# Mixing slabs moved ahead of the last first projection, six weight slabs multiplied unsplit, and the input's squares added in pairs on GpSimd

### What is the reference?

```python
u = rmsnorm(h, norm_mix_g)
z = u @ w_in                      # 2048 -> q 1024 | k 256 | v 256 | xr 1024 | gr 1024
attn = sliding-window attention(q, k, v)          # 128 keys, sinks, relative bias
hr = rg_lru(causal_conv(xr)); rec = hr * gelu(gr) # recurrence over all positions
mixed = concat(rmsnorm(attn), rmsnorm(rec))
h = h + mixed @ w_out             # 2048 x 2048
hid = square(relu(rmsnorm(h) @ w_up))             # 2048 -> 8192
h = h + hid @ w_down              # 8192 -> 2048
y = rmsnorm(h)
```

### What does the change do?

1. The input's lower halves are stored in the input's own order, and on cores 1 to 7 GpSimd copies the own 64 columns of them to a place beside the upper halves; so each `xr` step has two pieces of lower halves where it had three.
2. The squares of two input tiles are added on GpSimd, and TensorE sums the pair in one step.
3. The gate branch's slabs come earlier, and four `att` slabs come before the last `xr`.
4. On cores 1 to 7 the last four `att` slabs and the first two `rec` slabs are not split: the raw slab is multiplied in float32.
5. The residual is loaded earlier, and its first two blocks are added before the last recurrence. The input comes in five pieces, the first slab is split ahead of the input, and the extra places join the ring at other slabs.

```diff
-BETWEEN = [["kv"] * 4, ["q"] * 4, ["q"] * 4, ["gr"] * 2, ["gr"] * 2, ["gr"] * 2, ["gr"] * 2, []]
+BETWEEN = [["kv"] * 4, ["q"] * 4, ["q"] * 4, ["gr"] * 3, ["gr"] * 3, ["gr"] * 2, ["att"] * 4, []]
...
-S_FROM_ATT = X_SLAB[5] + 2 + RING
+S_FROM_ATT = X_SLAB[6] + RING
+S_FROM_X = X_SLAB[7] + RING + 2
+S_FROM_REC = S_REC + RING + 2
...
-XG = 2
+X_PIECES = [(0, 2), (2, 4), (4, 8), (8, 12), (12, 16)]
...
-            self.low_moving = [(0, 0, t + own, t + own + m), (1, 0, t + own + m, 2 * t), (1, own0 - m, t, t + own)]
...
+        self.low0 = self.t if first else self.t + self.own
+        self.x_cols = self.low0 + self.t
+        self.joins = {S_FROM_ATT: RING} if first else {S_FROM_ATT: RING, S_FROM_X: RING + 1, S_FROM_REC: RING + 2, S_FROM_REC + 1: RING + 3}
...
+        self.whole = set() if first else set(ATT_SLABS[4:]) | {S_REC, S_REC + 1}
+        self.split = [s for s in range(SLABS) if s not in self.whole]
...
                     if n == 0:
-                        for k in range(k0, k0 + KS):
+                        for k in range(k0, k0 + KS, 2):
                             input_sums(k)
...
-                pe.wait_ge(x_squared, k + 1)
+                pe.wait_ge(x_added, k // 2 + 1)
...
+            def whole_rows(s, out, operand, start, stop):
+
+                pe.wait_ge(slab_landed[PLACE[s]], 16 * (TURN[s] + 1))
+                for j in range(KS):
+                    ins = nc.tensor.matmul(out[0:own, :], operand(j), w_raw[PLACE[s]][:, j * CB:(j + 1) * CB],
+                                           start=start and j == 0, stop=stop and j == KS - 1)
                 ins.then_inc(slab_used, 1)
...
                 if name == "kv":
+                    if not first:
+                        pe.wait_ge(own_copied, i + 1)
...
+            for k in range(0, KT, 2):
+                a, b = sq[k % SQ_RING][:, :], sq[(k + 1) % SQ_RING][:, :]
+                pool.wait_ge(x_squared, k + 2)
+                nc.gpsimd.tensor_tensor(a, a, b, ALU.add).then_inc(x_added, 1)
+            if not first:
+                for i in range(KT // KS):
+                    k = slice(KS * i, KS * (i + 1))
+                    pool.wait_ge(xlo_ready, KS * (i + 1))
+                    nc.gpsimd.tensor_copy(x2[:, k, T:LOW0], x2[:, k, LOW0 + OWN0:]).then_inc(own_copied, 1)
             group_sum(0)
             group_sum(1)
...
+                if n == 7:
+                    dve.wait_ge(r_ready, 1)
+                    dve.wait_ge(h_landed, 16)
+                    for j in range(2):
+                        dve.wait_ge(slab_used, ATT_SLABS[2 * j + 1] + 1)
+                        residual(j, G_ATT + j, "att")
```

More of the change, by code:

```diff
@@ L66 @@
 N_OUT = D_MODEL // CB
-S_ATT = len(ORDER)
-S_REC = S_ATT + N_OUT * HEADS // KS
+S_TAIL = len(ORDER)
+ATT_SLABS = [i for i, k in enumerate(ORDER) if k == "att"]
+ATT_SLABS += range(S_TAIL, S_TAIL + N_OUT * HEADS // KS - len(ATT_SLABS))
+S_REC = ATT_SLABS[-1] + 1
 S_UP = S_REC + N_OUT * NB // KS
@@ L112, in __init__ @@
         self.gate_cols = [(i, i * self.lt // n, (i + 1) * self.lt // n) for i in range(n)]
[L117 to L126, removed]
-            self.low_moving = [(0, 0, t + own, t + own + m), (1, 0, t + own + m, 2 * t), (1, own0 - m, t, t + own)]
[L128 to L134, removed]
+        self.low0 = self.t if first else self.t + self.own
+        self.x_cols = self.low0 + self.t
+        self.joins = {S_FROM_ATT: RING} if first else {S_FROM_ATT: RING, S_FROM_X: RING + 1, S_FROM_REC: RING + 2, S_FROM_REC + 1: RING + 3}
+        self.places = RING + len(self.joins)
         self.lead = HI_RING if first else 2
[L137 to L140, removed]
+        self.whole = set() if first else set(ATT_SLABS[4:]) | {S_REC, S_REC + 1}
+        self.split = [s for s in range(SLABS) if s not in self.whole]
+        self.hi = {s: i for i, s in enumerate(self.split)}
         self.place, self.before = [], []
@@ L180, in _groups @@
         out += [(name, slabs[i:i + per]) for i in range(0, len(slabs), per)]
-    for name, first, count, per in (("att", S_ATT, N_OUT, 2), ("rec", S_REC, N_OUT, 2), ("up", S_UP, N_UP, KT // KS),
+    out += [("att", ATT_SLABS[2 * i:2 * i + 2]) for i in range(N_OUT)]
+    for name, first, count, per in (("rec", S_REC, N_OUT, 2), ("up", S_UP, N_UP, KT // KS),
                                     ("down", S_DOWN, N_OUT, HT // KS)):
@@ L193, in ends @@
 def ends(s, name):
-    if s < S_ATT or s not in GROUP_OF:
+    if s not in GROUP_OF:
         return None
@@ L264, in hymba_core @@
     slab_landed = [sem(f"slab_landed{i}") for i in range(PLACES)]
-    x_landed = [sem(f"x_landed{i}") for i in range(KT // XG)]
+    x_landed = [sem(f"x_landed{i}") for i in range(len(X_PIECES))]
     par_landed, con_landed, rel_landed = sem("par_landed"), sem("con_landed"), sem("rel_landed")
@@ L381, in programs @@
             reg_sq = reg_t
-            assert T_BYTES + L_BYTES >= 4 * SLAB * 4
-            extra_at = [reg_t + i * SLAB * 4 for i in range(4)]
+            reg_h = reg_t
+            assert T_BYTES + L_BYTES >= 4 * SLAB * 4 and D_MODEL * 4 <= Q_BYTES
+            extra_at = [reg_t + SLAB * 4, reg_x] + [reg_t + i * SLAB * 4 for i in (2, 3)]
         more = part(tag, at, nc.sbuf_usable_end)
@@ L515, in slab_load @@
                     sp.wait_ge(kv_stored, 16 if first else 32)
-                    if first:
-                        sp.dma_start(h[0:own, :], x_own).then_inc(h_landed, 16)
-                elif s == R.s_from_rec:
+                    sp.dma_start(h[0:own, :], x_own[0:own, :]).then_inc(h_landed, 16)
+                elif s == S_FROM_X:
+                    sp.wait_ge(slab_used, X_SLAB[NB - 1] + 1)
+                elif s == S_FROM_REC:
                     sp.wait_ge(hs_ready, NB)
                 sp.dma_start(w_raw[PLACE[s]][:, :], weights[s]).then_inc(slab_landed[PLACE[s]], 16)
-            for i in range(KT // XG):
-                sp.dma_start(x_raw[:, XG * i:XG * (i + 1), T:2 * T], x_in[:, XG * i:XG * (i + 1), :]).then_inc(x_landed[i], 16)
+            for i, (k0, k1) in enumerate(X_PIECES):
+                sp.dma_start(x_raw[:, k0:k1, LOW0:], x_in[:, k0:k1, :]).then_inc(x_landed[i], 16)
             for s in range(1, S_START + 1):
@@ L602, in xr @@
                                 pe.wait_ge(xlo_ready, k + 1)
[L603 to L607, removed]
+                            for c in parts:
+                                for bank, t0, t1 in R.halves:
+                                    ins = nc.tensor.matmul(ps[:, bank, 0:t1 - t0], w[:, k * P:(k + 1) * P], x2[:, k, c + t0:c + t1],
+                                                           start=k == 0 and c == 0 and w is hi, stop=k == KT - 1 and w is lo)
                     if n == 0:
-                        for k in range(k0, k0 + KS):
+                        for k in range(k0, k0 + KS, 2):
                             input_sums(k)
@@ L656, in slab @@
                     bank_free(g)
+                if s in R.whole:
+                    pe.wait_ge(gained, 1 + (name == "rec"))
+                    whole_rows(s, out, lambda j: mix[name == "rec"][1][:, k0 + j, :], start, stop)
+                    return
                 if name == "kv":
+                    if not first:
+                        pe.wait_ge(own_copied, i + 1)
                     outs = [(ps[0:NPREV, 6, :], lambda j: prev_stationary(k0 + j)), (ps[:, 7, :], lambda j: x_stationary(k0 + j))]
@@ L692, in gates @@
                     pe.wait_ge(o_ready, 1)
-                if n == 6 and not first:
-                    pe.wait_ge(gel_squared, 1)
+                    if not first:
+                        pe.wait_ge(gel_squared, 1)
+                if n == 6:
+                    pe.wait_ge(var_ready, 2)
+                    if not first:
+                        pe.wait_ge(gel_squared, 2)
                 for gi in range(2):
@@ L829, in attention @@
                     weigh_values()
-                if n == 6 and not first:
-                    turn_gel(0)
+                    if not first:
+                        turn_gel(0)
+                if n == 6:
+                    pe.wait_ge(tanh_x, 6)
+                    mixed_sums(0, 5)
+                    if not first:
+                        turn_gel(1)
             for n in range(NB):
@@ L852, in spread_gain @@
                 ins.then_inc(gain_ready, 1)
-            for s in range(S_ATT, SLABS):
+            for s in range(S_TAIL, SLABS):
                 slab(s)
@@ L859, in tensor_program @@
                     gates(NB - 1)
-                if s == S_ATT:
+                if s == S_TAIL + 2 and first:
                     pe.wait_ge(xp_ready, NB)
[L863 to L868, removed]
                     turn_gel(0)
@@ L902, in high @@
             def high(s):
-                if s >= SLABS:
+                if s not in R.hi:
                     return
+                i = R.hi[s]
                 act.wait_ge(slab_landed[PLACE[s]], 16 * (TURN[s] + 1))
-                if s >= HI_RING:
```

(107 more changed lines are left out.)

142 lines of the change are left out of this document (55 added, 87 removed).

### What does the profiler show before the change?

How to read it: one execution, slowest core, us unless ns; L and a number is a source line. 1 busy time by engine, 2 the same in 40 slices (tenths; PEclk the granted TensorE clock), 3 DMA queues, 4 the chain that set the end, 5 groups by cost and what they waited for, 6 DMA issues and landing times.

```text
span 661.5 us, 6871 instructions; the slowest of 8 cores (630.7 to 661.5 us)
## 1 busy us (share of the span) xinstructions
PE 540.9 (82%) x2608; PEld 418.8 (63%) x2608; DVE 520.4 (79%) x474; ACT 439.6 (66%) x391; POOL 12.3 (2%) x12
## 2 busy tenths in 40 slices
PE   0999999999999966769989888777697776876763
PEld 0897979799989844548767655455464444644542
DVE  3866775777777799999999988787778777877874
ACT  3664555765786565769999867776756656656663
POOL 0000000000010005000000000000000000000000
PEclk9999889899999967898999999999979998999997
DMA  7929857943496469999999999999999999999991
GB/s 195 321 108 291 298 126 263 308 176 101 172 291 226 113 235 321 340 340 357 349 332 343 330 348 345 338 343 330 350 347 337 339 332 353 346 339 340 345 341 41
DMA packets 30657, 189.40 MB, mean 286 GB/s; under 512 B 3665, under 2 KB 6137, under 8 KB 8537
## 3 DMA queue, kind: packets, MB, share of 16 engines
q1 hardware_dynamic: 29674, 187.87, 83.7%
q10 hardware_dynamic: 944, 1.02, 0.6%
HBM read 187.42 MB, written 1.70 MB: 286 GB/s over the span
## 4 chain that ended last, share of the span: by engine, by line
DMA 37%; PE 32%; DVE 23%; ACT 4%; issue 3%; SPq 1%; DVEq 0%; ACTq 0%
DMA w_raw<-weights 35%; PE ps L605 16%; DVE w_lo L1179 13%; PE ps L631 9%; DVE r_w_lo L1179 4%; ACT w_hi L908 3%; PE ps L697 2%; PE ps L618 2%; DMA r_h<-x_own 1%; DVE r_h L1455 1%; SPq L1594 1%; DVE r_h L1456 1%; DMA r_x_raw<-x_rest 1%; DVE r_hid L1574 1%; PE ps L733 1%
## 5 line engine op out<-in xcount | busy, mean ns | idle before, releaser
L1179 DVE TENSOR_TENSOR w_lo<-w_raw,w_hi 128x2048 fp32r<-128x2048 f32 x130 | 294.4, 2288 | 47.6 <-ACT w_hi L908 46.8
L908 ACT ACTIVATE w_hi<-w_raw 128x2048 fp32r<-128x2048 f32 x130 | 246.7, 1911 | 77.8 <-DMA w_raw<-weights 62.0
L1179 DVE TENSOR_TENSOR r_w_lo<-r_w_raw,w_hi 128x2048 fp32r<-128x2048 f32 x42 | 95.5, 2289 | 16.0 <-ACT w_hi L908 16.0
L908 ACT ACTIVATE w_hi<-r_w_raw 128x2048 fp32r<-128x2048 f32 x42 | 80.2, 1912 | 27.6 <-DMA r_w_raw<-weights 23.6
L605 PE MATMUL ps<-r_x,w_hi 128*128 128x264 f32 (+2 forms) x640 | 82.6, 285 | 18.0 <-ACT w_hi L908 16.9
L605 PEld LDWEIGHTS ps<-r_x,w_hi 128*128 128x128 f32 x640 | 81.6, 195 | 19.0 <-ACT w_hi L908 16.9
L631 PE MATMUL ps<-w_lo,r_hid 128*128 128x512 f32 x176 | 54.8, 435 | 33.3 <-DVE w_lo L1179 33.1
L631 PE MATMUL ps<-w_hi,r_hid 128*128 128x512 f32 x256 | 74.6, 415 | 1.2 <-ACT w_hi L908 0.7
L631 PE MATMUL ps<-w_hi,r_u 128*128 128x512 f32 x256 | 73.0, 408 | 2.0 <-ACT w_hi L908 1.9
L631 PEld LDWEIGHTS ps<-w_lo,r_hid 128*128 128x128 f32 x176 | 32.4, 200 | 54.5 <-DVE w_lo L1179 49.0
L631 PE MATMUL ps<-w_lo,r_u 128*128 128x512 f32 x180 | 53.2, 419 | 15.8 <-DVE w_lo L1179 15.8
(11 more groups left out here) (177 smaller groups left out, 521.9 us busy)
## 6 DMA issues: line engine op xcount, KB each, us to landing
w_raw<-weights SPq DMA_DIRECT2D x130, 1024.0 KB, 21.3
r_w_raw<-weights SPq DMA_DIRECT2D x42, 1024.0 KB, 32.0
r_x_raw<-x_rest SPq DMA_DIRECT2D x8, 528.0 KB, 10.9
r_gate_w<-w_gates ACTq DMA_DIRECT2D x6, 128.0 KB, 6.9
gy_dram<-r_gy SPq DMA_DIRECT2D x1, 512.0 KB
r_h<-x_own SPq DMA_DIRECT2D x1, 512.0 KB, 9.0
r_bias_p<-gy_dram SPq DMA_DIRECT2D x8, 48.0 KB, 2.7
y<-r_h SPq DMA_DIRECT2D x1, 288.0 KB, 4.0
```

The source lines that it names most:

```text
L908: A(w_hi[s % HI_RING][:, :], w_raw[PLACE[s]][:, :], ACT.Copy).then_inc(hi_ready, 1)
L1179: v.tensor_tensor(w_lo[p][:, :], w_raw[p][:, :], w_hi[s % HI_RING][:, :].bitcast(F32), ALU.subtract).then_inc(lo_ready, 1)
```

### How long did it take before?

| | us |
|---|---|
| time, median of 3 (lowest to highest) | 666.83 (664.18 to 668.1) |
| the profiled execution's own time | 663.27 |
| its span, slowest core (core 4) | 661.5 |
| spans of the 8 cores | 630.7 to 661.5 |
| PE (TensorE matmul) busy | 540.9 |
| DVE (VectorE) busy | 520.4 |
| ACT (ScalarE) busy | 439.6 |
| POOL (GpSimd) busy | 12.3 |
| HBM read | 187.42 MB, mean 286 GB/s |

### What was expected?

The prediction took the weight stream to bound the kernel from about 260 us, and TensorE, then VectorE, to set the pace before. Gains of 3, 4 and 6 us summed to 13 us, giving 654 us, range 643 to 667 us.

### Faster or slower?

Run time went down by 1.0%.

| | before | changed |
|---|---|---|
| time, median of 4 | 666.44 us | 659.13 us |
| lowest to highest | 664.18 to 668.1 | 658.33 to 660.08 |
| the profiled execution's own time | 663.27 | 658.89 |
| its span, slowest core | 661.5 (core 4) | 657.1 (core 7) |
| PE busy | 540.9 | 532.8 |

The ratio is 0.990, 95% interval 0.9878 to 0.9922: the changed kernel is 1.0% faster, 7.3 us by the medians. The same file timed again, on another occasion, gave 0.9899 (0.9857 to 0.9941).

The account below looks back on a forecast made before the run.

Parts of the forecast that it names:

- That what shortens the time up to the full stream of weights shortens the whole.: Before about 260 us, ahead of the full weight stream: any time saved there was claimed to shorten the whole kernel.
- Sums of squares: Input's float32 sums, in a stretch where TensorE is busy: half of 15.3 us goes, 3 us counted as gained.
- 128 matmuls of 64 columns that go: First projection: the matmuls go though not their columns, at an estimated 25 to 40 ns each, 4 us gained.
- The mixing slabs moved ahead and six of them unsplit: Mixing slabs: VectorE loses six splits, four slabs run during the recurrence's projection, TensorE pays more; 6 us net gained.
- The sum: The three gains, from sums, small matmuls and mixing slabs, taken together: 13 us.
- the other side: Slow GpSimd additions cost 5 us, unsplit slabs 12 us of TensorE; kernel ends at 672 us; chance of slower 0.12.

### Why was the prediction right in its direction and off in its terms?

The main cause of the measured outcome is the number of matmuls in the first projection. With the own lower columns copied on GpSimd, each of the eight `xr` steps has 96 matmuls in place of 112, over the same columns. A step takes 11.6 us in place of 13.3. That part alone, put into the kernel before, took the time from 665.34 to 651.22 us, ratio 0.9797 (0.9760 to 0.9834). With the lower halves multiplied in three pieces again, and nothing else edited, the changed kernel took 667.65 us, 0.6% above the kernel before. The whole change reached only 659.13 us (657.49 us beside the 651.22 us, on the same chip), since its other parts together cost 6.3 us, above all by a new wait of TensorE, worth 8.8 us when it alone is taken out.

*That what shortens the time up to the full stream of weights shortens the whole.* Right. The DMA share is 1.00 at 341 to 342 GB/s at 400 to 500 us before and after. With the copies alone the last first projection ended 15.1 us earlier and the kernel 14.1 us.

*Sums of squares: the prediction took 7.7 us off TensorE and counted 3 us as gained.* Near in size, wrong in its reason. TensorE's sums fell from 15.3 to 9.4 us where squares are added in pairs on GpSimd first. With TensorE summing every tile by itself again in the changed kernel, the first `xr` step ended 2.4 us later by the medians of cores 1 to 7, and the kernel took 659.46 us, 2.7 us more by the ratios (intervals just overlapping). The prediction let GpSimd hold TensorE up with additions of 3.1 us, by a row of 512 columns. They took 1.42 us. The row was of an addition that stood behind a VectorE instruction of 2.29 us; the same trace has one of that shape at 1.04 us. What took part of the gain was VectorE: beside an addition its tensor_scalar took 1.54 us where it takes 0.49 us alone, and GpSimd's additions cost VectorE 8.6 us in all for the input.

*128 matmuls of 64 columns that go: the prediction counted 4 us, at 25 to 40 ns each.* That they cost something beyond their columns was right, the size three times too small, and the price came from no row. Four of 28 matmuls less saved 0.42 us at the same columns: 105 ns each and 13.4 us in all. The trace of before has both halves of it. The 64-column matmul itself holds the stream for only 45 ns, not far from the price taken. But the matmul behind it takes 205 ns where the others of its length take 120 ns, and this delay was left out.

*The mixing slabs moved ahead and six of them unsplit: the prediction counted 6 us net gained.* This is the step that failed. The unsplit slabs relieved VectorE as said (10.3 us busy at 240 to 260 us, before 19.7), and cost TensorE 3.6 us each at full clock, near the 4.0 us foreseen. With all slabs split the kernel took 658.99 us, so the six are worth 1.7 us or nothing. What the prediction left out is a new wait of TensorE. With four `att` slabs ahead of the last projection, the fifth needs the PSUM bank of the first block. VectorE frees it with a residual that is put behind the last conv branch (the convolution of what an `xr` step gave), and so behind the last `xr` step itself. TensorE waited 6.2 us, and had a lower clock behind it (0.54 granted on average over 3.5 us); with all slabs split it waited as long. With nothing but the residual moved ahead of the conv branch the kernel took 648.78 us, ratio 0.9768 (0.9736 to 0.9800), 8.8 us less than the changed kernel. The prediction also put nothing for what more slabs between two `xr` steps do there: by the traces the four stretches between the last five steps take 48.2 us in the changed kernel and 27.7 us with the copies alone, of which the four slabs more explain 7.5 us. How much of that comes back at the end was not run.

*The sum and the other side.* The sum, 13 us, was made of 3 + 4 + 6 us. Undone one at a time, the parts are worth about 2.7 us for the pairs and 1.7 us for the unsplit slabs, neither clear of its interval, 10.5 us for two pieces in place of three (14.1 us for the copies in the kernel before), and minus 8.8 us for the wait. The changed kernel without that wait (0.9768) is not clear of the copies alone (0.9797, 0.9760 to 0.9834), so the pairs, the unsplit slabs and the new order together show no gain even then. That the result, 7.3 us, came out on the forecast side and within the range is in part luck: a term three times too small and a term of the wrong sign offset each other. The feared side was that GpSimd would hold up the first projection and the unsplit slabs would cost 12 us of TensorE. GpSimd was fast enough. The unsplit slabs did cost TensorE some 6 x 1.7 = 10 us more than split ones, but splitting them did not make the kernel faster. What the new order of the slabs is worth by itself was not run.

### What carries over to other kernels?

Price a short matmul by what the stream loses with it, not by its columns: look at the start of the matmul behind it. Here a piece of 64 columns cost 105 ns, and merging it paid even though an idle engine had to copy data for it; for pieces of 512 columns, at 235 ns each, the columns count. When a row of the trace is taken as a price, look at what ran beside it: the addition of 3.02 us took 1.04 us where VectorE was idle. When work is moved ahead of a barrier, follow the buffers it fills to whoever empties them: the emptying has to move ahead of the barrier as well, or the next user of the buffer waits for the barrier. And undo the parts of a combined change one at a time, since here one part brought 14 us and the rest cost 6.

### What did the runs show of the hardware?

In this stream a matmul of 264 columns with a new weight load of 128 columns took about 121 ns from start to start, and one of 512 columns 0.94 / 4 = 235 ns. A matmul of 64 columns took 45 ns, but the one behind it 205 ns in place of 120. In float32, four matmuls of 512 columns took 7.08 / 2 = 3.5 us at full clock, 0.88 us each, and a split slab of the same weights with eight matmuls about 1.9 us. GpSimd's addition of 528 columns took 1.42 us beside VectorE's input work, and the tensor_scalar beside it 1.54 us, three times its 0.49 us; the two-input instruction of VectorE rose from 0.77 to 1.04 us on average. An addition of 512 columns took 1.04 us with VectorE idle and 3.02 us when it started 0.17 us behind a VectorE instruction of 2.29 us with two inputs.
